# Key products of two heads on separate halves of the array's columns, layer 1 of a two-layer decoder

## The chip, the core and the metric

The kernel runs on one core of a Trainium2 chip, in fp32 throughout. The metric is the device time of one execution in microseconds (us), as the median of the runs; lower is better. TensorE (PE) multiplies, VectorE (DVE) and ScalarE (ACT) work on SBUF and PSUM, GpSimd (POOL) helps a little, and SyncE (SP) issues nearly all transfers.

## What is computed

The reference is a decoder trunk of two layers on x of 256 positions by 1024 features. Layer 0 has two kinds of attention side by side, layer 1 a latent attention; each is followed by a mixture of 32 experts in which every position uses two. The part that matters here is layer 1's attention, cut:

```python
z = h @ w_in
cq, ckv, kr = jnp.split(z, (256, 256 + 128), axis=-1)
q = (rms_norm(cq, q_norm_g) @ w_q_up).reshape(B, S, 16, 64 + 32)
q = concatenate([q[..., :64], apply_rope(q[..., 64:], cos, sin)], axis=-1)
kv = (rms_norm(ckv, kv_norm_g) @ w_kv_up).reshape(B, S, 16, 64 + 64)
k_rope = apply_rope(kr[:, :, None, :], cos, sin)
k = concatenate([kv[..., :64], broadcast_to(k_rope, (B, S, 16, 32))], axis=-1)
v = kv[..., 64:]
o = causal_attention(q, k, v, 96 ** -0.5)
```

The 64 key features of each of the 16 heads come from the 128 latent features of each position. These are the key products.

## The kernel before

Every engine has its own program, in the order written; semaphores tie them together. The 256 positions are two tiles of 128. Layer 0 runs first, then its experts, then layer 1's projections and attention, then layer 1's experts.

Layer 1's keys are kept transposed in `kT1`: features on partitions (64 key features on 0 to 63, the 32 rotary features on 64 to 95), then head and position. A key product (`key_value_product`, kind "k", line 804) takes one head's 128x64 slice of the weights as the stationary operand and the latents `ckvT`, 128 features by 256 positions, as the moving one, and gives 64x256 in PSUM. Index `i` stands for a pair of heads, 2i and 2i + 1. The two results lie side by side in one PSUM bank, both on partitions 0 to 63, columns 0 to 255 and 256 to 511. ACT copies both into `kT1` with one instruction (`key_value_out`, line 1033) and signals `kv_evac`. Each fp32 matmul appears in the trace as two records.

A list `proj1`, written out by hand, orders the projection on PE and ACT: query products q0 to q7 (line 787), the transposes T0 to T7 of the rotated queries (line 768, which ACT copies to `qT1` on line 1021), and between them value products (line 801, copied on line 1031) and key pairs: pair 0 after T2, pair 1 after T3, pairs 2 and 3 after T5, ahead of T6 and T7. DVE rotates the queries (lines 1285 and 1175 to 1178) between the product and the transpose. A product waits until the bank that it fills, used four products earlier, has been read.

What isn't needed at once is in `late`: value products in attention steps 0 and 1, key pairs 4 to 7 in steps 2 to 5, one each, with the banks 2 and 3 in turn.

Attention has one step for each head. In step s PE computes the scores (lines 615, 616), then a late product, from step 7 on two output products (line 667), then transposes the probabilities of step s - 2 (line 632), and in every second step makes the value products of two heads (lines 659, 661). These write partitions 64r to 64r + 63 of one bank for head r. DVE takes the maximum (lines 1221 to 1225), ACT the exponentials (lines 951, 953), then copies the transposed probabilities of step s - 2 (line 961), then a late product, then a pair's output (line 981). The first scores wait for all early copies and all of `qT1`; step 7's scores wait for all key copies.

Further on, the output products, the router and the experts of layer 1 follow. SP loads the expert weights with lines 353 and 359. The third quarter's loads wait until the gate and up products (line 850) of the first are done, later loads for the places that the quarters before them leave.

Of the kernel before, what the change touches and what calls it, by code (L numbers as in the profile page):

```python
# [37 lines left out]
def trunk(nc, x, attn_norm, ev_w_in, ev_lambda_q1, ev_lambda_k1, ev_lambda_q2, ev_lambda_k2, ev_subln, ev_w_out,  # L38
          od_w_in, od_q_norm, od_kv_norm, od_w_q_up, od_w_kv_up, od_w_out, ffn_norm, moe_w_group, moe_b_group,
          moe_w_expert, moe_b_expert, moe_w_gate, moe_w_up, moe_w_down, final_norm, rope_tab, out):  # L40
    _, S, D = x.shape
# [18 lines left out]
    NOPE = QH - RR  # L60
# [5 lines left out]
    with ctx:  # L66
# [3 lines left out]
        def sem(name):  # L70
            return ctx.enter_context(nc.semaphore(name))
# [22 lines left out]
        kT1 = qk_raw[:, NH1 * S:2 * NH1 * S].rearrange("p (h s) -> p h s", h=NH1)  # L94
# [35 lines left out]
        ckvT = lat[:, 2 * S:3 * S]  # L130
# [100 lines left out]
        q_roped, kv_evac, qrT_ready, qT_evac = sem("q_roped"), sem("kv_evac"), sem("qrT_ready"), sem("qT_evac")  # L231
# [298 lines left out]
        def _(pe):  # L530
            mm, tr = nc.tensor.matmul, nc.tensor.transpose
# [62 lines left out]
            def attention(l):  # L594
                for s in range(NSTEP + 3):
# [22 lines left out]
                    if l == 0:  # L618
                        value_products(value_products_at(s))
                    elif s < len(late):  # L620
                        if s >= 2:
                            pe.wait_ge(kv_evac, kv_early + s - 1)
                        key_value_product(*late[s], ps[2 + s % 2])
# [122 lines left out]
            def project1():  # L746
# [12 lines left out]
                for what, i in proj1:  # L759
# [20 lines left out]
                    if what == "q":  # L780
                        if i == 0:
                            pe.wait_ge(stream_loaded[1], 16 * 5)
                        t, g = divmod(i, 4)
                        if i == 4:
                            pe.wait_ge(cT_evac, 2)
                        for c in range(2):
                            m = mm(b[:, 0:4 * QH], cqT[:, c, P * t:P * t + P], wq[:, c, 4 * QH * g:4 * QH * g + 4 * QH],
                                   start=(c == 0), stop=(c == 1))
                        m.then_inc(qmm_ready, 1)
                    else:  # L790
                        if (what, i) == kv_list[0]:
                            pe.wait_ge(kv_up_loaded, 16)
                        if (what, i) == kv_list[1]:
                            pe.wait_ge(cT_evac, 2)
                        key_value_product(what, i, b)

            def key_value_product(what, i, b):
                wkv = kv_up_raw.rearrange("p (h k d) -> p h k d", h=NH1, k=2)
                if what == "v":
                    t, n = divmod(i, 2)  # L800
                    m = mm(b[:, :], ckvT[:, P * t:P * t + P], wkv[:, 8 * n:8 * n + 8, 1, :], start=True, stop=True)
                else:
                    for r in range(2):
                        m = mm(b[0:NOPE, S * r:S * r + S], wkv[:, 2 * i + r, 0, :], ckvT, start=True, stop=True)  # L804
                m.then_inc(kvmm_ready, 1)

            def route(l):
# [100 lines left out]
        def _(act):  # L908
# [37 lines left out]
            def attention(l):  # L946
                for s in range(NSTEP + 4):
# [14 lines left out]
                    if l == 1 and s < len(late):  # L962
                        key_value_out(*late[s], ps[2 + s % 2])
# [19 lines left out]
            def project1():  # L983
# [31 lines left out]
                for what, i in proj1:  # L1015
                    if what == "latents":
                        latents_out(1)
                    elif what == "T":
                        t, g = divmod(i, 4)
                        act.wait_ge(qrT_ready, i + 1)  # L1020
                        nc.scalar.copy(qT1[0:QH, 4 * g:4 * g + 4, P * t:P * t + P],
                                       ps[4 + i % 2][0:QH, :].rearrange("p (b s) -> p b s", b=4)
                                       ).then_inc(qT_evac, 1)
                    elif what != "q":
                        key_value_out(what, i, ps[mm1.index((what, i)) % 4])

            def key_value_out(what, i, b):
                act.wait_ge(kvmm_ready, kv_list.index((what, i)) + 1)
                if what == "v":
                    t, n = divmod(i, 2)  # L1030
                    nc.scalar.copy(vh[:, t, 512 * n:512 * n + 512], b[:, :]).then_inc(kv_evac, 1)
                else:
                    nc.scalar.copy(kT1[0:NOPE, 2 * i:2 * i + 2, :].rearrange("p h s -> p (h s)"), b[0:NOPE, :]
                                   ).then_inc(kv_evac, 1)

            def route(l):

# [459 lines left out]
```

## Time and profile before

| what | value |
|---|---|
| median of 3 runs | 730.02 us (729.61 to 730.13) |
| the profiled execution's own time | 730.3 us |
| its span, first to last instruction | 728.4 us |
| PE busy | 640.2 us, 88% of the span |
| DVE, ACT busy | 197.7 us, 169.4 us |
| DMA, mean over the span | 317 GB/s |
| mean granted clock of TensorE | 0.944 |

The shares are means over stages that differ: in the projection and attention of layer 1 the DMA engines are idle for long stretches, in the expert stages they are full. The chain that ended last gives PE 54%, the DMA queue and its transfers 21% and 17%. An instruction's "idle before" is followed by what ended it; a duration is that of one instruction, and two of them on one engine can overlap at their ends.

### The profile page before, as it was taken

The numbers are of one execution on the slowest core, as the hardware profiler recorded it, in microseconds if no ns is written. First come the engines' busy times: TensorE is split into PE (matmuls) and PEld (weight loads), VectorE is DVE, ScalarE is ACT, GpSimd is POOL, SyncE is SP. The second block draws the span as 40 slices with busy tenths as digits, with TensorE's granted clock in tenths as the row PEclk, the third lists the DMA queues.
The fourth block names the chain that finished last, engine by engine and source line by source line (L and its number), as shares of the span: only waits on it lengthen the run. The fifth ranks groups of instructions, "written<-read, shape, count | busy, mean of one in ns | idle before, by whom it ended". The sixth has DMA issues, their size and how long they took to land.

```text
span 728.4 us, 9844 instructions
## 1 busy us (share of the span) xinstructions
PE 640.2 (88%) x3460; PEld 300.1 (41%) x3461; DVE 197.7 (27%) x734; ACT 169.4 (23%) x407; POOL 11.9 (2%) x22
## 2 busy tenths in 40 slices
PE   7999998999967969698899999989999586699685
PEld 3444565454422414144335566455244143244141
DVE  2312366171201111121034565161221120112013
ACT  2010366122011002012023586133102001102003
POOL 3000000000000000000000200000000000000000
PEclk9999999999979779799799999999999898899899
DMA  9788556253999999999999736450699999999993
GB/s 306 272 339 296 202 195 255 92 230 119 413 410 403 420 402 415 406 402 410 406 370 418 274 133 211 200 231 1 265 402 420 401 415 409 403 406 414 401 403 127
DMA packets 69929, 231.20 MB, mean 317 GB/s; under 512 B 11152, under 2 KB 11152, under 8 KB 53264
## 3 DMA queue, kind: packets, MB, share of 16 engines
q1 hardware_dynamic: 69088, 230.78, 81.1%
q8 instruction: 13, 0.21, 0.1%
q10 hardware_dynamic: 816, 0.11, 0.1%
q14 instruction: 12, 0.10, 0.0%
HBM read 229.82 MB, written 1.05 MB: 317 GB/s over the span
## 4 chain that ended last, share of the span: by engine, by line
PE 54%; SPq 21%; DMA 17%; DVE 4%; issue 2%; ACT 2%; ACTq 0%; DVEq 0%
SPq L359 21%; DMA weights<-in_moe_w_down 14%; PE ps L569 10%; PE ps L667 7%; PE ps L867 7%; PE ps L850 7%; PE ps L838 3%; PE ps L883 3%; DMA weights<-in_moe_w_up 2%; PE ps L616 2%; PE ps L589 2%; PE ps L754 2%; PE ps L615 1%; PE ps L632 1%; PE ps L804 1%
## 5 line engine op out<-in xcount | busy, mean ns | idle before, releaser
L867 PE MATMUL ps<-weights,scr 128*32 128x512 f32 x544 | 89.5, 788 | 64.7 <-DMA weights<-in_moe_w_down 62.3
L850 PE MATMUL ps<-weights,scr 128*32 128x512 f32 x1088 | 120.3, 594 | 1.7 <-DMA weights<-in_moe_w_up 1.7
L569 PE MATMUL ps<-weights,hT 128*128 128x512 f32 x160 | 72.5, 611 | 0.8 <-DVE hT L1147 0.8
L838 PEld LDWEIGHTS ps<-scr,vh 128*128 128x128 f32 x544 | 63.3, 192 | 9.7 <-issue 8.6
L850 PEld LDWEIGHTS ps<-weights,scr 128*32 128x32 f32 x1088 | 33.8, 110 | 74.9 <-issue 73.1
L838 PE MATMUL ps<-scr,vh 128*128 128x128 f32 x544 | 63.7, 275 | 0.9 <-issue 0.9
L867 PEld LDWEIGHTS ps<-weights,scr 128*32 128x32 f32 x544 | 16.7, 129 | 113.9 <-DMA weights<-in_moe_w_down 73.4
L883 PE MATMUL ps<-scr 128*128 128x512 f32 x136 | 63.4, 609 | 0.0
L667 PE MATMUL ps<-weights,hT 128*128 128x512 f32 x128 | 59.4, 595 | 0.0
L569 PEld LDWEIGHTS ps<-weights,hT 128*128 128x128 f32 x160 | 30.8, 196 | 37.8 <-issue 36.3
L883 PEld LDWEIGHTS ps<-scr 128*128 128x128 f32 x136 | 24.9, 194 | 42.8 <-issue 42.8
L536 PE MATMUL ps<-xs,ident 128*128 128x512 f32 x80 | 42.2, 617 | 0.0
L1377 DVE TENSOR_TENSOR scr<-scr,ps 128x256 f32<-128x256 f32 x17 | 10.2, 602 | 106.4 <-ACT scr L1056 106.4
L1369 DVE COPY scr<-ps 128x512 f32<-128x512 f32 x17 | 11.8, 692 | 94.4 <-PE ps L838 94.4
L1056 ACT ACTIVATE scr<-ps 128x256 f32<-128x256 f32 x17 | 6.5, 383 | 130.1 <-PE ps L850 130.1
L1392 DVE COPY scr<-ps 128x256 f32<-128x256 f32 x17 | 7.2, 425 | 107.5 <-PE ps L875 107.5
L1066 ACT COPY scr<-ps 128x512 f32<-128x512 f32 x17 | 9.9, 585 | 101.9 <-PE ps L867 101.9
L667 PEld LDWEIGHTS ps<-weights,hT 128*128 128x128 f32 x128 | 23.3, 190 | 19.6 <-issue 19.0
L1053 ACT COPY scr<-ps 128x512 f32<-128x512 f32 x17 | 9.9, 585 | 88.1 <-PE ps L838 88.1
L1394 DVE COPY scr<-ps 128x512 f32<-128x512 f32 x17 | 11.8, 692 | 45.2 <-PE ps L867 45.2
L616 PE MATMUL ps<-weights 128*128 128x256 f32 (+1 forms) x64 | 19.1, 380 | 0.0
L1197 DVE TENSOR_TENSOR scr<-ps,rope 128x512 f32<-128x512 f32 x8 | 5.5, 692 | 49.8 <-PE ps L569 28.7
(216 smaller groups left out, 616.2 us busy)
## 6 DMA issues: line engine op xcount, KB each, us to landing
weights<-in_moe_w_gate SPq DMA_DIRECT2D x64, 1024.0 KB, 14.0
weights<-in_moe_w_up SPq DMA_DIRECT2D x64, 1024.0 KB, 16.0
weights<-in_moe_w_down SPq DMA_DIRECT2D x128, 512.0 KB, 11.7
weights<-in_ev_w_in SPq DMA_DIRECT2D x5, 2048.0 KB, 9.4
weights<-in_ev_w_out SPq DMA_DIRECT2D x2, 2048.0 KB, 8.1
weights<-in_od_w_out SPq DMA_DIRECT2D x2, 2048.0 KB, 11.1
weights<-in_ev_w_in SPq DMA_DIRECT2D x4, 512.0 KB, 6.3
weights<-in_od_w_in SPq DMA_DIRECT2D x1, 1664.0 KB, 6.7
```

Source lines behind the costliest of these rows:

```text
L359: sp.dma_start(w_dn[:, DN_AT, e, :, 512 * n:512 * n + 512], down_dram[l, q * LANES + e, :, :, 512 * n:512 * n + 512]).then_inc(dn_loaded[p ...
L536: mm(ps[bank][:, :], ident[:, :], xs[:, 0, 0:512], start=True, stop=True)
L569: m = mm(ps[4 + i % 4][:, :], hT[:, c, P * t:P * t + P], w[n % 2][:, c, :], start=(c == 0), stop=(c == C - 1), skip_group_check=True)
L589: m = mm(ps[2 + t][:, :], hT[:, c, P * t:P * t + P], w[:, c, :], start=(c == 0), stop=(c == C - 1), skip_group_check=True)
L616: mm(ps[4 + s % 2][:, P:3 * P], q[0:K, P:S], k[0:K, 0:S], start=True, stop=True).then_inc(s_ready, 1)
L667: return mm(ps[WO_BANK[l][2 * t + n]][:, :], oT[:, c, P * t:P * t + P], w[:, c % 4, 512 * n:512 * n + 512], start=(c == 0), stop=(c == C - 1),
L754: m = mm(ps[4 + t][:, 0:ODN], hT[:, c, P * t:P * t + P], w[:, c, :], start=(c == 0), stop=(c == C - 1), skip_group_check=True)
L838: m = mm(ps[4 + c // 4][:, P * (c % 4):P * (c % 4) + P], hp[:, t, P * c:P * c + P], pick[:, t].rearrange("p e s -> p (e s)"), start=(t == ...
L850: m = mm(ps[6][SLOTS * e:SLOTS * e + SLOTS, :], xgT[:, c, SLOTS * e:SLOTS * e + SLOTS], w_gu[:, GU_AT[half][e // 2], e % 2, :, c, :], star ...
L867: m = mm(ps[4 + n][SLOTS * e:SLOTS * e + SLOTS, :], hidT[:, c, SLOTS * e:SLOTS * e + SLOTS], w_dn[:, DN_AT, e, c, 512 * n:512 * n + 512], ...
L883: m = mm(ps[2 * t + n][:, :], comb[:, P * t:P * t + P], ysb[:, 512 * n:512 * n + 512], start=False, stop=False, skip_group_check=True)
L1369: V.tensor_copy(xgT[:, 4:8, :].rearrange("p c s -> p (c s)"), ps[5][:, :]).then_inc(xgT_d[l], 1)
```

## The change

The second head of a pair writes partitions 64 to 127 of the bank's first 256 columns, where it wrote partitions 0 to 63 of the columns 256 to 511; the product thereby uses the other 64 columns of the array. ACT copies each head with an instruction of its own: the first from partitions 0 to 63, the second from partitions 64 to 127, both to partitions 0 to 63 of `kT1`. The signal stays on the last of the two.

```diff
                 else:
                     for r in range(2):
-                        m = mm(b[0:NOPE, S * r:S * r + S], wkv[:, 2 * i + r, 0, :], ckvT, start=True, stop=True)
+                        m = mm(b[NOPE * r:NOPE * r + NOPE, 0:S], wkv[:, 2 * i + r, 0, :], ckvT, start=True, stop=True)
                 m.then_inc(kvmm_ready, 1)
...
                 else:
-                    nc.scalar.copy(kT1[0:NOPE, 2 * i:2 * i + 2, :].rearrange("p h s -> p (h s)"), b[0:NOPE, :]
-                                   ).then_inc(kv_evac, 1)
+                    nc.scalar.copy(kT1[0:NOPE, 2 * i, :], b[0:NOPE, 0:S])
+                    nc.scalar.copy(kT1[0:NOPE, 2 * i + 1, :], b[NOPE:2 * NOPE, 0:S]).then_inc(kv_evac, 1)
```

NOPE is 64 and S is 256.

## Rows read from the trace of the kernel before

**Rows 1.** Busy time by stage: stretch, length, engines, clock, DMA share, GB/s.

```profile
401.00:418.00 17.00, 16.39 (x75) 9.73 (x73) 9.28 (x35) 9.00 (x18) 3.69 (x1) 1.00 0.68 263
418.00:433.00 15.00, 14.84 (x81) 9.24 (x82) 9.20 (x53) 12.25 (x40) 0.00 (x0) 1.00 0.25 94
```

**Rows 2.** The chain that ended last, in the projection: start, us, what.

```profile
406.92 1.01 PE ps L804 x4
...
414.51 1.87 PE ps L804 x8
416.38 1.01 PE ps L768 x8
417.39 0.77 issue
```

**Rows 3.** The same chain, in attention steps 2 to 6.

```profile
422.08 1.01 PE ps L804 x4
...
427.86 0.58 PE ps L659 x4
...
431.65 0.33 PE ps L632 x3
```

**Rows 4.** The timeline, PE: start, us from first start to last end, line.

```profile
406.85 1.08 PE L804 MATMUL ps<-gain,weights 128*64 128x256 f32 x4
...
427.79 0.65 PE L659 MATMUL ps<-scr,vh 128*64 128x256 f32 x4
```

**Rows 5.** The same chain, a job of the experts: 64 records, four column groups.

```profile
494.81 7.05 PE ps L850 x64
```

**Rows 6.** The timeline, ACT and DVE at the projection's end; [idle before <- releaser].

```profile
414.55 0.58 ACT L1021 COPY weights<-ps 96x512 f32<-96x512 f32 x1 [1.15 <-PE ps L768]
...
415.60 0.22 DVE L1178 TENSOR_TENSOR scr<-scr 128x64 f32<-128x64 f32 x1
...
416.42 0.58 ACT L1033 COPY weights<-ps 64x512 f32<-64x512 f32 x1 [0.28 <-PE ps L804]
416.99 1.07 ACT L1021 COPY weights<-ps 96x512 f32<-96x512 f32 x2
418.08 1.28 ACT L951 ACT_TABLE_LOAD   x1
```

**Rows 7.** The timeline, ACT in attention steps 3 to 5.

```profile
425.15 0.40 ACT L951 ACTIVATE scr<-scr,st 128x128 f32<-128x128 f32 x1 [0.32 <-DVE st L1225]
...
426.40 0.57 ACT L1033 COPY weights<-ps 64x512 f32<-64x512 f32 x1
427.30 0.40 ACT L951 ACTIVATE scr<-scr,st 128x128 f32<-128x128 f32 x1 [0.32 <-DVE st L1225]
...
430.43 0.40 ACT L951 ACTIVATE scr<-scr,st 128x128 f32<-128x128 f32 x1 [1.31 <-DVE st L1225]
...
431.32 0.45 ACT L961 COPY scr<-ps 128x384 f32<-128x384 f32 x1
```

**Rows 8.** The timeline, PE's weight loads that waited for ACT, steps 5 and 6.

```profile
429.44 0.62 PEld L804 LDWEIGHTS ps<-gain,weights 128*64 128x64 f32 x4 [0.33 <-ACT weights L1033]
...
431.91 0.20 PEld L659 LDWEIGHTS ps<-scr,vh 128*64 128x64 f32 x4 [0.17 <-ACT scr L961]
```

**Rows 9.** Busy time by stage, ahead of and behind the stream of expert weights.

```profile
490.00:515.00 25.00, 24.57 (x201) 12.35 (x200) 3.13 (x10) 7.17 (x9) 0.00 (x0) 1.00 0.01 2
...
544.00:700.00 156.00, 122.59 (x781) 50.41 (x780) 26.01 (x80) 20.72 (x35) 0.00 (x0) 0.91 1.03 409
```

**Rows 10.** The timeline of SP's queue: the second and the third quarter's first loads.

```profile
478.69 0.33 SPq L353 DMA_DIRECT2D weights<-in_moe_w_gate  x1
...
515.08 0.35 SPq L353 DMA_DIRECT2D weights<-in_moe_w_gate  x1
```

**Rows 11.** Groups by line, ACT, 395 to 434 us: out<-in xcount | busy us, mean ns.

```profile
L1007 ACT COPY gain<-ps 32x128 f32<-32x128 f32 x2 | 0.5, 256 | 0.0
L981 ACT COPY hT<-ps 128x256 f32<-128x256 f32 x1 | 0.4, 366 | 0.0
```

## The prediction

> **What bounds the kernel now.** I read the stages first, by busy time of each engine [rows 1]. In both stretches that hold the edited lines (401 to 418 us and 418 to 433 us) TensorE (PE) is busy 16.39 of 17 us and 14.84 of 15 us, ScalarE (ACT) 9.00 and 12.25, and the granted clock is 1.00, that is 2.4 GHz. A busy PE need not be the bound, so next comes the chain that ended last [rows 2, 3]: in both stretches it runs from one PE product to the next, and the key products of line 804 stand in it with their full length: 1.01 us for a pair of heads (four records, two for each fp32 matmul), 1.87 us for pairs 2 and 3 back to back. One hole shows: 0.77 us ahead of the first scores, called "issue" [rows 2]. ACT fills it: it is still copying the last two query tiles until 416.99 + 1.07 = 418.06 [rows 6], and the scores wait for those copies.
>
> Pairs 0 to 3 lie in the projection, one after each of the transposes T2 and T3 and two after T5; pairs 4 to 7 lie in attention steps 2 to 5, one a step.
>
> Then what follows. The stream of expert weights that fills the rest of the span starts with loads that SyncE issues at 515.08, when the first quarter's gate and up products are done [rows 10]; the DMA share is 0.01 in the 25 us before and 1.03 in the 156 us behind [rows 9]. Nothing is queued there that would keep an earlier start from counting, so what PE gains before 515 should move the end by the same amount.
>
> **The PE term.** Today both heads of a pair use the same 64 columns, so four records of 256 columns run in turn: 1.01 us. The price after the change can be read in this trace: the value products of line 659 have the same form (128 rows by 64 columns, 256 moving columns, four records, two heads), but their two heads lie on partitions 0 to 63 and 64 to 127. They take 0.58 us in the chain [rows 3], against 1.01. The records agree: the four of line 804 spread over 1.08 us, those of line 659 over 0.65 [rows 4]. The gate products go further: 64 records of 512 columns in four column groups take 7.05 us [rows 5], 0.11 us each. Bounds: no overlap (1.01) and 0.58. I take 0.58, the row of the same form: 1.01 - 0.58 = **0.43 us a pair**, and 8 x 0.43 = 3.44 us if PE stayed the bound everywhere. Banks and PE's order stay as they are; no wait is added.
>
> **The ACT term.** One copy of 64x512 (0.58 us [rows 6], eight of them) becomes two of 64x256. A copy of 256 columns takes 0.366 us [rows 11]. Copies overlap a little: two query copies of 0.58 take 1.07 together [rows 6], so the second starts 0.49 after the first, 0.09 before its end. A 256-column copy thus holds ACT 0.28, and a pair of copies takes 0.28 + 0.37 = 0.65: **+0.07 us a pair**. The second copy goes from partitions 64 to 127 to 0 to 63, and no row that I read moves data across partitions on ACT. So I bound its price: each half as long as today's whole copy, 0.49 + 0.58 = 1.07 a pair (+0.49); or each as the shortest copy, 0.256 [rows 11], 0.17 + 0.26 = 0.43 (-0.15). I take 0.65, since the row has the same columns and source. Below, e is what a pair costs beyond that: e = 0.42 at the far end, -0.22 at the near one. Behind the second copy on ACT are the query copies in the projection, and in attention the next step's exponentials.
>
> **Projection.** Pairs 0 and 1 give 0.86; the rotations on DVE move along, being released by the transposes. For pairs 2 and 3 the second pair adds only 1.87 - 1.01 = 0.86 today, so 0.15 of the 1.01 is paid once, on entering; at two heads abreast they take 0.15 + 2 x 0.43 = 1.01, another 0.86 less. T7 needs the last rotation: 415.60 + 0.22 = 415.82 today [rows 6], 414.96 when moved 0.86, ahead of T7, which then starts near 415.2. PE's last transposes end 1.72 earlier. ACT: T5's copy (414.55, 0.58 long) moves to 413.69 to 414.27, pair 2's copies to 414.27 to 414.92, pair 3's from 414.83, T6's copy starts at 415.39, T7's at 415.88 and ends at 416.46, against 418.06: **-1.60**. So 0.12 of the 1.72 goes to the copies, and the first scores move with T7's copy. In general this term is -1.60 + 2e.
>
> **Attention.** Pairs 4, 5 and 6 shorten the path 0.43 each: -1.29. PE's step falls from 2.15 (425.15 to 427.30 on ACT) to 1.72. ACT's own step is 2.15 less its idle 0.32 and an overlap of 0.09, 1.74, and 1.81 with the split [rows 7]: slower than PE by 0.09 for three steps. That is taken up ahead of the exponentials of step 5, where ACT sat idle 1.31 [rows 7]. Pair 7 is different. The value products behind it in step 6 wait today for ACT's copy of the transposed probabilities: 0.17 idle, released by line 961 [rows 8]. That copy (431.32) follows the exponentials of step 5 (430.43), and these follow scores issued ahead of pair 7 [rows 7]. So they move by 1.29 only; PE gets there 0.43 earlier and waits. I count pair 7 at nothing: its gain turns into a wait on line 961. PE's wait of 0.33 for pair 5's copy ahead of pair 7 [rows 8] goes too, without a gain of its own. Attention: **-1.29**.
>
> For dear copies: ACT's idle ahead of exponentials 3, 4 and 5 is 0.32 + 0.32 + 1.31 = 1.95, with overlaps 2.22; three pairs of copies add 3 x (0.07 + e), and the scores of step 7 wait for pair 7's copies as well. This term is then about -2.2 + 4e, or -1.29 if that is the later.
>
> On this the Trainium skill, "TensorEngine Tiling (Array Packing)", section Performance Considerations, has a rule that speaks against the change: packing the array speeds up TensorE, not the emptying of PSUM, which may become the bottleneck. The waits on lines 961 and 1033 agree so far; by the array alone the sum would be -3.44, with copies in the way -2.89.
>
> **Sum.** -1.60 - 1.29 = -2.89 us. The profiled execution took 730.3 us (span 728.4 and 1.9 around it), so 727.4; the median of the runs is 730.02, 0.3 lower, so **727.1 us**.
>
> **Rivals.** 0.2% is 1.46 us, about what a measurement of this kernel tells from no change: faster means under 728.6, slower over 731.5.
> - PE alone counts: copies hide and pair 7 pays: -3.44, 726.6. Against it: the 0.17 wait on line 961 [rows 8].
> - Dear copies: each half costs what the whole does, e = 0.42: -0.76 - 0.52 = -1.28, 728.7. For it: nothing shows the price of moving partitions; against it: copies here go by columns [rows 11].
> - The heads don't overlap. PE keeps 1.01 and ACT adds 2 x 0.07 ahead of T7's copy and 0.07 at the wait ahead of pair 7: +0.2, 730.2. Lines 659 and 850 speak against it [rows 3, 5].
> - The gain is covered later by transfers: 730.0. The DMA share of 0.01 ahead of 515 speaks against it [rows 9].
> - Slower: the copy that moves partitions is so slow that ACT sets the pace. The sum -3.8 + 6e crosses zero at e = 0.63. If the second copy holds ACT as long as its longest instruction in this stretch, the table load of 1.28 us [rows 6], e is 1.28 - 0.28 = 1.0 and the sum +2.2: 732.2. Against it: today's copies stand between exponentials without such a load. The skill's rule on emptying PSUM, taken to its end, is this case.
>
> **How the numbers follow.** Forecast (-2.4 to -3.2) 0.62; PE alone 0.13; dear copies, still over 0.2% faster, 0.09; dearer, within 0.2%, 0.02; no overlap 0.07; covered 0.03; slower 0.04. So faster 0.62 + 0.13 + 0.09 = 0.84, same 0.02 + 0.07 + 0.03 = 0.12, slower 0.04. The range reaches from PE alone less 0.3 (the gap of profile and median) to dear copies, 728.7, and 0.1 for rounding: 726.3 to 728.8. The cases outside hold 0.16.
>
> **What would show it.** Right: line 804's four records spread over about 0.65 us; line 1033 with 16 copies near 0.37 us; the hole ahead of the first scores still there, ended by line 1021; a longer wait on line 961 (some 0.4 us more) ahead of the value products of step 6; the first weight loads at about 515.08 - 2.9 = 512.2, and the same stream behind them. Wrong: records of line 804 in turn; a second copy longer than the first; first loads at 512.2 with the end unmoved, which would mean that something else starts the stream; or a stretch in which the clock falls to its lower level where it is 1.00 now.

## The result, and the profile after

The changed kernel takes 728.98 us (median; 728.49 to 729.68), the kernel before, run beside it, 730.09: a ratio of 0.9983, 95% interval 0.9977 to 0.999. That is 1.1 us less, 0.17%: within 0.2%, and 0.2 us above the end of the range (728.8). The profiled execution took 729.2 us (span 727.4, against 728.4). The same kernel in another batch (experiment 12) took 728.57 against 730.14, 1.57 less, which lies inside the range; so the size of the miss is uncertain by some 0.4 us, and neither batch reaches the 2.9.

To see where 2.9 forecast microseconds became 1.1, I cut both spans at points that every kernel of this case has, and compare the pieces: the first load of the output weights, the first scores, the weight load behind the last scores, the third quarter's first load (the 515.08 of [rows 10]), the load of the final norm's gain, the first store of the output, the end.

| us | weights to scores | scores to the load behind the last | to the third quarter | to the gain's load | to the first store | to the end |
|---|---|---|---|---|---|---|
| before | 22.08 | 34.25 | 62.67 | 188.92 | 20.07 | 4.33 |
| changed | 20.92 | 33.04 | 62.69 | 188.96 | 20.93 | 4.88 |
| difference | -1.16 | -1.21 | +0.02 | +0.04 | +0.86 | +0.55 |

The timeline of SP's queue, before (the third quarter's row is in [rows 10]):

```profile
396.08 0.38 SPq L347 DMA_DIRECT2D weights<-in_od_w_out  x1
...
704.00 1.23 SPq L465 DMA_DIRECT2D gain<-in_final_norm  x1
724.07 1.54 SPq L469 DMA_DIRECT2D out_y<-xs  x2
```

The same, after:

```profile
395.98 0.39 SPq L347 DMA_DIRECT2D weights<-in_od_w_out  x1
...
512.63 0.35 SPq L353 DMA_DIRECT2D weights<-in_moe_w_gate  x1
...
701.59 1.23 SPq L465 DMA_DIRECT2D gain<-in_final_norm  x1
722.52 1.53 SPq L469 DMA_DIRECT2D out_y<-xs  x2
```

So the change gains 1.16 + 1.21 = 2.37 us, and this stands, but for 0.06, through 250 us of expert work, up to the gain's load (704.00 to 701.59, of which 0.10 had been there at 396). The last 25 us give back 0.86 + 0.55.

**The edited stretch, after.** The chain that ended last, projection and attention (answers to [rows 2, 3]):

```profile
406.81 0.58 PE ps L804 x4
...
414.19 0.37 ACT weights L1033
414.56 0.37 ACT weights L1034
414.96 0.37 ACT weights L1033
415.34 0.38 ACT weights L1034
415.71 1.18 issue
416.90 0.46 PE ps L615 x2
```

The timeline of ACT, same kernel (answers to [rows 6, 7]):

```profile
415.34 0.37 ACT L1034 COPY weights<-ps 64x256 f32<-64x256 f32 x1
415.73 1.06 ACT L1021 COPY weights<-ps 96x512 f32<-96x512 f32 x2
...
423.37 0.37 ACT L1034 COPY weights<-ps 64x256 f32<-64x256 f32 x1
423.64 0.40 ACT L951 ACTIVATE scr<-scr,st 128x128 f32<-128x128 f32 x1
...
425.68 0.40 ACT L951 ACTIVATE scr<-scr,st 128x128 f32<-128x128 f32 x1
...
427.89 0.40 ACT L951 ACTIVATE scr<-scr,st 128x128 f32<-128x128 f32 x1
428.90 0.48 ACT L961 COPY scr<-ps 128x384 f32<-128x384 f32 x1
```

A pair on PE now costs 0.58, as line 659 did. The four copies of pairs 2 and 3 stand in the chain in PE's place: they start 0.37 to 0.40 apart, each as long as it takes, with no overlap. In attention ACT shows no idle time ahead of the exponentials of steps 3 to 5 (before: 0.32, 0.32 and 1.31 [rows 7]).

The timeline of PE's weight loads, same kernel, step 6 (answer to [rows 8], where this wait was 0.17):

```profile
429.43 0.20 PEld L659 LDWEIGHTS ps<-scr,vh 128*64 128x64 f32 x4 [0.56 <-ACT scr L961]
```

**The tail.** The timeline of PE, before, from the last-but-one quarter's down products (line 867):

```profile
687.85 3.64 PE L867 MATMUL ps<-weights,scr 128*32 128x512 f32 x16 [5.67 <-DMA weights<-in_moe_w_down]
693.25 1.92 PE L867 MATMUL ps<-weights,scr 128*32 128x512 f32 x16 [1.27 <-DMA weights<-in_moe_w_down]
695.10 3.70 PE L883 MATMUL ps<-scr 128*128 128x512 f32 x8
...
703.45 7.07 PE L850 MATMUL ps<-weights,scr 128*32 128x512 f32 x64 [1.07 <-DMA weights<-in_moe_w_up]
```

The same view, after, with two rows of the edited stretch ahead (answers to [rows 4]):

```profile
406.74 0.65 PE L804 MATMUL ps<-gain,weights 128*64 128x256 f32 x4
...
429.44 0.65 PE L659 MATMUL ps<-scr,vh 128*64 128x256 f32 x4 [0.33 <-ACT scr L961]
...
685.55 3.64 PE L867 MATMUL ps<-weights,scr 128*32 128x512 f32 x16 [5.75 <-DMA weights<-in_moe_w_down]
690.92 3.64 PE L867 MATMUL ps<-weights,scr 128*32 128x512 f32 x16 [1.10 <-DMA weights<-in_moe_w_down]
694.49 3.89 PE L883 MATMUL ps<-scr 128*128 128x512 f32 x8
...
701.88 7.07 PE L850 MATMUL ps<-weights,scr 128*32 128x512 f32 x64
```

The second 16 records of line 867 take 3.64 us in place of 1.92, and PE reaches the last gate and up products (line 850) with no wait left, where it used to wait 1.07 for weights. 1.72 (line 867) + 0.19 (line 883) - 1.07 = 0.84, the +0.86 of the table but for 0.02. The granted clock says why. Busy time by window (PE, PEld, DVE, ACT, POOL; then granted clock, DMA share, GB/s), before:

```profile
685.00:690.00 5.00, 2.15 (x12) 0.60 (x16) 0.00 (x0) 0.00 (x0) 0.00 (x0) 0.50 1.05 387
690.00:695.00 5.00, 3.73 (x26) 0.71 (x18) 0.42 (x1) 0.58 (x1) 0.00 (x0) 0.83 1.05 422
```

And after:

```profile
685.00:690.00 5.00, 4.26 (x18) 0.88 (x18) 0.15 (x1) 0.59 (x1) 0.00 (x0) 0.50 1.06 401
690.00:695.00 5.00, 4.08 (x17) 1.08 (x18) 0.65 (x2) 0.00 (x0) 0.00 (x0) 0.51 1.01 421
```

In both, PE has waited 5.7 us for down weights and then runs at 0.50, which is 1.2 GHz. Before, the clock is back at 2.4 GHz for the second half; after, it is not, in this execution.

**The end.** DMA from 718 us on: the instruction queue's row, and the issues of the output with the median us to landing. Before:

```profile
q14 instruction: 1, 0.01, 0.1%
...
out_y<-xs SPq DMA_DIRECT2D x2, 512.0 KB, 2.7
```

After:

```profile
q14 instruction: 2, 0.02, 0.3%
...
out_y<-xs SPq DMA_DIRECT2D x2, 512.0 KB, 3.3
```

Over the whole span this queue, which fetches programs, moves 13 pieces instead of 12; the other instruction queue moves 13 in both. The additional piece comes between 724 and 725 us, while the stores are under way, and these land 0.6 us later: the +0.55. ACT is the engine whose program grew, by eight copies.

### The profile page after: what moved, and what is told of

The parts are those of the page before. It is cut to its first block, busy times and chain, and to the rows that moved or that the text cites. A ratio compares the mean times of both kernels' runs of the same rounds, so it can differ in the third digit from the quotient of the medians.

```text
span 727.4 us, 9852 instructions
## 1 busy us (share of the span) xinstructions
PE 636.8 (88%) x3460; PEld 297.6 (41%) x3461; DVE 197.5 (27%) x734; ACT 171.0 (24%) x415; POOL 11.8 (2%) x22
## 4 chain that ended last, share of the span: by engine, by line
PE 54%; SPq 21%; DMA 16%; DVE 4%; ACT 2%; issue 2%; ACTq 0%; DVEq 0%
SPq L359 21%; DMA weights<-in_moe_w_down 15%; PE ps L569 10%; PE ps L867 8%; PE ps L667 7%; PE ps L850 7%; PE ps L838 4%; PE ps L883 3%; PE ps L589 2%; PE ps L616 2%; PE ps L754 2%; PE ps L615 1%; PE ps L632 1%; PE ps L659 1%; PE ps L787 1%
```

## The experiments

What had to be told apart: is the missing gain the clock in the tail (A in the expectations), the longer program of ACT that is fetched once more beside the stores (C), or the copies? Each kernel is timed against the kernel before of its own batch (730.03 to 730.15). "Tail" is the time from the gain's load to the first store (20.07 before, 20.93 changed), "end" that from there to the end of the span (4.33, 4.88).

**1. The split alone.** Before, with two copies of 256 columns and both heads still on the same partitions.

```diff
-  nc.scalar.copy(kT1[0:NOPE, 2*i:2*i+2, :] ..., b[0:NOPE, :]).then_inc(kv_evac, 1)
+  nc.scalar.copy(kT1[0:NOPE, 2*i, :], b[0:NOPE, 0:S])
+  nc.scalar.copy(kT1[0:NOPE, 2*i+1, :], b[0:NOPE, S:2*S]).then_inc(kv_evac, 1)
```

> The products of before, but two copies of 64x256 for a pair, both from partitions 0 to 63. Theory A, that the split alone makes the copies dear: the second copy starts 0.37 to 0.40 us after the first, as in the changed kernel, a pair holds ScalarE some 0.76 us, the copy of the last query tile ends about 0.3 us later than before, and the time rises by 0.2 to 0.6 us. Theory B, that the move across partitions makes them dear: the second copy starts 0.28 us after the first, a pair holds 0.65, and the time rises by no more than 0.2 us.

Measured 730.73 (ratio 1.0009, 1.0 to 1.0019). The two edited stages are those of before, 22.06 and 34.25: sixteen copies for eight cost nothing while none moves partitions. ACT's timeline in this kernel:

```profile
414.63 0.37 ACT L1033 COPY weights<-ps 64x256 f32<-64x256 f32 x1 [0.42 <-PE ps L804]
414.90 0.36 ACT L1034 COPY weights<-ps 64x256 f32<-64x256 f32 x1
...
416.07 1.07 ACT L1021 COPY weights<-ps 96x512 f32<-96x512 f32 x2
```

The second copy starts 0.27 behind the first: the 0.28 on which the forecast rested. In the changed kernel the same two are 0.37 apart. The program has eight more copies, 13 fetches and an end of 4.90. The time rises by 0.6 all the same, more than the 0.2 expected of copies that cost nothing: the loss lies outside the edited stages. In the profiled execution it is 0.57 at the end, and 1.07 more in the stage to the third quarter, 63.74 (of that below), against 0.91 less ahead of the output weights' first load.

**2 and 3. PE kept busy in the first of the two waits for down weights.** PE's loop over pairs of quarters is unrolled for its last pair, and five products of the identity, which nobody reads (the kernel's helper at line 533), stand in the wait of that pair's first quarter; once on the changed kernel, once on the one before.

```diff
-  with pe.Fori(0, QUARTS // 2) as i: ...
+  with pe.Fori(0, QUARTS // 2 - 1) as i: pair_of_quarters(i, False)
+  pair_of_quarters(QUARTS // 2 - 1, True)
   # in the second job loop of pair_of_quarters:
   pe.wait_ge(hidT_sb[l], job + 1)
+  if last and half == 0 and l in (1,): keep_clock(5, 5)
```

> The changed kernel; in layer 1 PE's loop over pairs of quarters runs three times and the last pair is written out behind it, and there PE multiplies five products of 0.86 us more while it waits for the down weights of the last quarter but one. Theory A, that the rest of the gain is lost to the clock there: the granted clock stays at 1.00 from 680 to 700 us, both halves of the down products of that quarter take 1.92 us instead of 3.64, the last gate and up products wait for their weights again, and the time is 2.0 to 2.6 us below before, that is 0.8 to 1.3 below the changed kernel. Theory B, that it is lost in the last transfers whatever PE does: 0.9 to 1.3 us below before, as the changed kernel.

> Before, with the same five products in the same wait. Theory A (the clock cost time in the changed kernel alone, since before still waited 1.07 us for weights behind it): no change, within 0.3 us. Rival: the lower clock cost time in both, and this kernel gains 0.8 us or more as well, so that the products say nothing on the change.

On the changed kernel 728.72 (ratio 0.9981, 0.9972 to 0.9991), tail 20.48; on the one before 730.18 (1.0005, 0.9994 to 1.0016), tail 19.89. This is inconclusive, and 2 lies in neither of its two expected ranges (it is 1.42 below). In 2 the first half of the down products now runs in 1.92, but PE then waits 3.11 us for the second half's weights and is back at half clock for part of what follows (line 867's second half takes 2.41, line 883 4.86). The profiled execution of 3 is one of two of its eleven that took 3.4 us more than the median; 2.7 of that lie in the stage to the third quarter, 65.40.

**4. The unrolling without the products**, the control to 2 and 6.

> The changed kernel with the last pair of quarters written out behind PE's loop, without further products: what the writing out alone does. Both theories: as the changed kernel, 0.9 to 1.3 us below before; if it is 2.0 or more below, the gain of the run with five products is not theirs.

729.05 (0.9986, 0.9977 to 0.9995): the time of the changed kernel. But its profiled execution shows a tail of 19.90, with the clock back in time: so the edited stretch's new timing doesn't by itself cost the 0.86. That execution is the fastest of the eleven (727.26) and doesn't stand for the median. The unrolled program of PE is also longer: in 2, 3, 4, 6 and 7 the other instruction queue moves 17 or 18 pieces instead of 13.

**5. ACT's program shortened.** The two written-out quarters of ACT's expert loop become one body, so the program is shorter. Copies and exponentials stay as they are, but ACT now loads its tables in every job, 34 times in this loop instead of 18 (the loads of 1.28 us ahead of lines 1053 and 1056). This makes ACT 20 us busier (191.3 against 171.0), in time in which it otherwise waits.

```diff
-  with act.Fori(0, QUARTS // 2) as i:
-      for half in range(2):
-          q = 2 * i + half
+  with act.Fori(0, QUARTS) as q:
```

> The changed kernel, with ScalarE's expert loop over quarters in one body instead of two, so that its program is shorter than before's. Theory C: 12 fetches or fewer, the last store ends 4.3 us after its first issue, and the time is 0.4 to 0.8 us below the changed kernel, so 1.5 to 1.9 below before (2.4 where the clock is kind at the end). Rival: the length of the program does nothing: 0.9 to 1.3 us below before.

727.86 (0.9968, 0.9956 to 0.9981): 2.29 us below the kernel before, with the edited stages as in the changed kernel (20.91 and 33.03). It shows 12 fetches, an end of 4.34 and a tail of 20.10: neither loss of the last 25 us is there, and nearly the whole 2.37 arrives in the median: 2.29. Its profile is no clean sum, though: the stage to the third quarter takes 63.75 (granted clock 0.79 from 484 to 492, 1.00 in the changed kernel), and the time up to the output weights is 0.9 us shorter. Over all kernels here these two pieces vary, 62.7 to 65.4 and 395.1 to 396.4, in no order that follows the edits. The first goes with the clock: in the nine profiles with 1.00 from 484 to 492 it is 62.7, in four with 0.79 it is 63.74 or 63.75, in one with 0.72 it is 65.4.

**6. Products in both waits**: as 2, with the line inside the loop over the halves.

```diff
   for n in range(2):
+      if last and half == 0 and l in (1,): keep_clock((6, 3)[n], 5)
       # wait for the down weights of half n
```

> The changed kernel with PE's last pair of quarters written out, and products in both waits for the down weights of the last quarter but one: six ahead of the first half, three ahead of the second. Theory A, the clock: at full clock from 680 to 700 us, both halves 1.92 us, the last gate and up products wait about 1 us for weights, 19.9 us from the final gain's load to the first store instead of 20.9; with the longer store 1.6 to 2.0 us below before. Rival, no part of the clock: 0.9 to 1.3 below before.

728.51 (0.9976, 0.9966 to 0.9986), 0.54 below its control 4. That ran in another batch, and the changed kernel alone differs by 0.41 between two batches, so a gain in the median is not shown. The timeline of PE (line 870 is 867 here, 851 is 850):

```profile
679.14 5.42 PE L536 MATMUL ps<-xs,ident 128*128 128x512 f32 x12 [0.29 <-ACT scr L1069]
684.62 1.92 PE L870 MATMUL ps<-weights,scr 128*32 128x512 f32 x16
...
700.22 7.07 PE L851 MATMUL ps<-weights,scr 128*32 128x512 f32 x64 [1.07 <-DMA weights<-in_moe_w_up]
```

With work in the wait both halves run in 1.92, the wait for weights ahead of the last gate products is back at 1.07, and the tail is 19.99. This fits the half clock as what makes the +0.86, where it happens: records at 0.51 take 3.64, at full clock 1.92. The tail alone doesn't prove the products' part, as 4 has 19.90 without them; this execution too is the fastest of its runs (727.43). The end stays at 4.94, with 13 fetches.

**7. Both, 5 and 6.**

> Both at once: ScalarE's loop in one body and PE's products in both waits. Theories A and C together: nothing is left between what the attention gained and the end, 2.2 to 2.7 us below before. If either is wrong, 1.5 to 2.0; if both, 0.9 to 1.3.

728.04 (0.9966, 0.9952 to 0.9979), 2.11 below the kernel before, just short of the 2.2 that both theories together asked for, and no less than 5 alone: where ACT's program is short, keeping the clock up adds nothing that these five executions show.

**8. The kernel before with eight more copies on ACT**, of one column each, at the start of layer 0's experts, where ACT waits anyway.

```diff
   act.wait_ge(bounds_ready[l], 1)
+  if l == 0:
+      for k in range(8): nc.scalar.copy(st[:, 134 + k:135 + k], ones[:, 0:1])
```

> Before, with eight small copies more on ScalarE ahead of layer 0's first expert job, where it waits for PE. Its program is then as long as the changed kernel's. Theory C, that a longer program of ScalarE is fetched once more while the output is stored: 13 fetches on the second instruction queue instead of 12, the last of them between start and end of the stores, the last store ends 4.9 us after the first is issued instead of 4.3, and the time is 0.4 to 0.8 us above before. Rival, that the fetch goes with the split copies in another way or with chance: 12 fetches, 4.3 us, no change within 0.3 us.

The trace shows what C says: 13 fetches, stores that land after 3.3 us, an end of 4.96 and all other stages as before. The time shows less: 730.27 (1.0002, 0.9993 to 1.0011), +0.24 with an interval that holds zero. In all fourteen profiles the end goes with the fetches: 13 of them and 4.88 to 4.96 in the seven whose ACT program is eight copies longer than before, 12 and 4.29 to 4.37 in the seven where it is as before or has the short loop. The short loop executes more instructions on ACT (431 against 415 in 5), so it is the length of ACT's program, not what it executes, that brings the fetch; its price in the median is not shown here to be the 0.6 of the profiled one (experiment 1, with the same fetch, was 0.6 slower).

**9. The kernel before with ACT's short loop**, the control to 5.

> Before, with ScalarE's expert loop over quarters in one body: the same edit that brought the changed kernel to 2.3 us below before. Theory C: before has no fetch in its stores, so there is nothing to take away: 12 fetches or fewer, 4.3 us, no change within 0.3 us. Rival, that the loop itself gains, whatever the key products do: 0.8 to 1.5 us below before.

729.86 (0.9997, 0.9988 to 1.0006), 12 fetches, an end of 4.36: the loop alone, with its additional table loads, gives nothing that can be told from no change. So the 0.7 to 1.1 us by which 5 beats the changed kernel (728.57 in 12, 728.98 above) looks like what the change had lost, not like a gain of the loop's own.

**10. Pair 7 in its old form**, on top of 5 (one execution).

```diff
+  o = b[0:NOPE, S*r:S*r+S] if i == 7 else b[NOPE*r:NOPE*r+NOPE, 0:S]
```

> The changed kernel with ScalarE's loop in one body, and pair 7 as before: both heads on the same columns, one copy. My step, that pair 7 gains nothing since the value products of step 6 wait for ScalarE: 33.0 us from the first scores to the load that follows the last ones, within 0.1 of the changed kernel. Rival, that its 0.43 us count: 33.4 to 33.5.

727.35. Scores to the load behind the last take 33.03, as with pair 7 changed. The timeline of PE:

```profile
426.19 1.08 PE L805 MATMUL ps<-gain,weights 128*64 128x256 f32 x4
...
428.72 0.65 PE L659 MATMUL ps<-scr,vh 128*64 128x256 f32 x4
```

The pair takes its old 1.08, and the weight loads of the value products behind it wait 0.23 for ACT's copy (line 962 here), where they waited 0.56. Pair 7 is worth nothing, as counted. In the tail this execution has 2.99 us for the second 16 records and 20.62 in all: ACT's short program doesn't keep the clock from coming back late.

**11. The moving copies of pairs 2 and 3 on DVE**, on top of 5; DVE makes them behind its last rotations, and the first scores wait for both engines.

```diff
+  elif i in (2, 3):   # ACT
+      nc.scalar.copy(kT1[0:NOPE, 2*i, :], b[0:NOPE, 0:S]).then_inc(kv_evac, 1)
+  for i in (2, 3):    # DVE
+      V.tensor_copy(kT1[0:NOPE, 2*i+1, :], ps[...][NOPE:2*NOPE, 0:S]).then_inc(kv_evac_dve, 1)
```

> The changed kernel with ScalarE's loop in one body, and the second copies of pairs 2 and 3 on VectorE, behind its last rotation. If ScalarE's copies set the first scores: the last query tile's copy ends 0.4 to 0.7 us earlier, 20.3 to 20.5 us from the first load of the output weights to the first scores instead of 20.9, and the time is 2.5 to 3.1 us below before. If PE's transposes or VectorE's rotation set them, 20.9 and 2.0 to 2.5.

727.19 (0.9958, 0.9944 to 0.9971): 2.84 us below the kernel before, the fastest of all. Its timeline:

```profile
414.45 0.77 DVE L1295 COPY weights<-ps 64x256 f32<-64x256 f32 x2
414.74 1.06 ACT L1023 COPY weights<-ps 96x512 f32<-96x512 f32 x2 [0.20 <-PE ps L770]
```

ACT now waits 0.20 for the query transposes, where these waited for ACT, and weights to scores falls from 20.91 to 20.51, which is 1.57 less than before.

**12. The changed kernel a second time**, in another batch.

> The changed kernel once more, for a second execution's trace. What doesn't hang on chance stays: 20.9 us from the first load of the output weights to the first scores, 33.0 to the load behind the last scores, 13 fetches, 4.9 us for the stores. The clock part, if it goes by where the wait for the last quarters falls, may differ: 19.9 to 20.9 us from the final gain's load to the first store. Time 0.7 to 1.7 us below before; if the stores take 4.3, the fetch isn't the program's length.

728.57 (0.9977, 0.9968 to 0.9987), 1.57 below the kernel before: stages as in the first profile, tail 20.85 again (3.64 us for both halves of line 867), end 4.90.

## Why the prediction was off

- **The PE term** held: 0.58 in the chain, 0.65 from first start to last end, and 1.08 for pairs 2 and 3 together. The rival without overlap falls, and so does the one in which transfers cover the gain: it reaches 704 us whole.
- **The projection** was forecast at -1.60 + 2e with e = 0, and gave -1.16. The form held; the failed step is "a 256-column copy thus holds ACT 0.28". The four copies hold ACT from 414.19 to 415.73, 1.54 us, or 0.77 a pair where 0.56 was counted: e = 0.21, and -1.60 + 0.42 = -1.18. Experiment 1 shows that the split isn't it, experiment 11 that the copies are: without the two moving ones the term is -1.57 (ACT then makes two copies fewer, so this is not the forecast's e = 0). I bounded e from 0.42 down, so the value lies between the ends, but I took the row without a move for it.
- **Attention** was forecast at -1.29 and gave -1.21. Pair 7 is worth nothing, as argued (experiment 10), and the weight loads' wait on line 961 grew as forecast, from 0.17 to 0.56. The 0.08 are missing on ACT: counted from the first scores, the exponentials of step 5 come 1.28 earlier (427.89), but that copy (428.90) only 1.16. ACT's step was counted at 1.81 and took 2.04 (423.64 to 425.68); it just meets the exponentials of step 5, with no idle left, so by this row a dearer copy would have cost more.
- **"What PE gains before 515 should move the end by the same amount"** is the step that made most of the miss: of the 1.93 us between forecast and spans, 1.41, against 0.52 in the two terms above. It held for 190 us and failed in the last 25, in two places that [rows 9, 10] don't reach: I had checked the start of the stream and its mean, 544 to 700, but not what follows it. In the profiled executions the half-clock stretch costs 0.86 there, as it lasts through the second half of the down products, and eight more instructions in ACT's program cost 0.55 by a fetch beside the stores (experiments 1, 5, 8). -2.37 + 0.86 + 0.55 is -0.96, against 1.0 between the spans and 1.1 between the medians.
- **The list of what would prove it wrong** came near both signs: it had first loads at 512.2 (512.63) with the end unmoved, where the end moved less, and a clock at its lower level where it stood higher. Its reading of the first, that something else starts the stream, was wrong: the stream moved with the loads.
- **Open**: how the loss splits between the two in the median. -2.37 + 0.86 + 0.55 is the account of one profiled execution of each kernel, while pieces far from the edit vary by about 1 us from one execution to the next (experiment 5). By the medians, 5 removes the fetch and gains 0.7 to 1.1, which is more than the 0.55; 6 only keeps the clock up and is 0.54 below its control, not safely told from none; both together gain no more than 5; and adding the fetch costs 0.24 in 8, zero not excluded, and 0.6 in 1. In the tail the four unshifted kernels without the products take 1.92 for the second half (before, 1, 8, 9), and of the six shifted ones three do so (4, 5, 11), while the changed kernel's two take 3.64 and 10 takes 2.99: what brings the clock back sooner or later in one execution is not settled.

On the emptying of PSUM the rule of the Trainium skill, "TensorEngine Tiling (Array Packing)", section Performance Considerations, held for the projection: the array's gain ran into ACT's copies, and the hole ahead of the first scores grew from 0.77 to 1.18. The Trainium skill names a fourfold speedup there; here two heads are packed. The same section advises to use both ScalarE and VectorE for it; experiment 11 does so and gets 0.40 us in that stage.

## What to carry to other kernels

Follow a forecast gain to the last store: read the last stretch of the trace as closely as the edited one, above all where PE waits for weights at half clock and what lies beside the final stores. Count the instructions that an edit adds to an engine's program, also where they run in idle time. When two products are packed side by side on the array, price the copy that brings the second one down as one that doesn't overlap its neighbours, and give it to an engine that isn't in the chain.

## What the runs showed of the hardware

- On ACT, copies from PSUM next to one that moves 64 partitions don't overlap: 0.37 to 0.40 us from start to start for 64x256, against 0.27 without the move (experiment 1). An exponential that reads SBUF starts 0.27 behind such a copy (423.37, 423.64). Whether the other source partition or the move itself does it was not separated.
- The length of ACT's program shows at the other end of the kernel: 12 or 13 fetches, and with the thirteenth the stores land after 3.3 us instead of 2.7, in all fourteen profiles. In the Trainium skill, "Runtime: NRT & Kernel Launch", section Instruction fetch mechanics, programs are fetched in blocks of 256 instructions and the cost of crossing into the next is called mostly hidden. The traces agree in kind, in that eight more instructions bring one piece more; a piece of this queue has some 8 KB (0.10 MB in 12), and no run here shows how many instructions it holds. The cost was not hidden in the profiled executions, as the fetch fell beside the last stores.
- After a wait of 4.3 to 5.8 us for weights 16 products ran in 3.2 to 3.6 us (3.64 at a granted clock of 0.50 in the changed kernel), and the next 16 in 1.92, 2.99 or 3.64, with the same timing of the edited stretch (experiments 5, 10 and the changed kernel). That a shift of 2.4 us decides it is not shown.
